# Spare products in the front, folds in three places, fewer weight remainders on GpSimd

**Trace summary.** The page is one execution under the profiler, slowest core; times in us unless marked ns, Lnnn a source line. Parts: engine busy times, 40 slices in busy tenths (PEclk is TensorE's granted clock), DMA queues, the critical chain, the costliest instruction groups (busy, mean ns, idle before and its releaser), DMA issues.

```text
span 463.8 us, 10401 instructions; the slowest of 8 cores (458.6 to 463.8 us)
## 1 busy us (share of the span) xinstructions
PE 434.3 (94%) x3513; PEld 414.1 (89%) x3513; DVE 312.9 (67%) x561; ACT 219.5 (47%) x486; POOL 151.2 (33%) x177
## 2 busy tenths in 40 slices
PE   5999999999999989899999898998979998999995
PEld 2998999899999989898888787997979998899995
DVE  1883886799867787344454459585788898867652
ACT  3951323377675332322444243265565655465541
POOL 1001010122211559570000001031499577427461
PEclk9799999999999999899999999999998999899999
DMA  7911011110314877253311374676567767686841
GB/s 206 326 51 48 0 47 46 47 47 1 138 32 153 249 248 253 102 174 115 114 48 55 140 254 154 220 226 191 190 221 261 240 212 253 216 267 224 281 139 52
DMA packets 22063, 72.35 MB, mean 156 GB/s; under 512 B 2936, under 2 KB 4476, under 8 KB 22012
## 3 DMA queue, kind: packets, MB, share of 16 engines
q1 hardware_dynamic: 21436, 70.97, 46.7%
q10 hardware_dynamic: 576, 0.72, 0.4%
HBM read 70.51 MB, written 1.17 MB: 155 GB/s over the span
## 4 chain that ended last, share of the span: by engine, by line
PE 56%; DVE 13%; DMA 10%; issue 9%; ACT 6%; POOL 5%; SPq 1%; DVEq 1%; POOLq 0%; ACTq 0%
PE ps L983 15%; PE ps L660 10%; DMA w_ring<-w_units 8%; PE ps L1003 7%; DVE w_lo L1684 3%; PE ps L1004 3%; POOL w_lo L1912 3%; ACT w_hi L1284 3%; DVE acc L1527 3%; PE ps L977 3%; PE ps L881 2%; PE ps L866 2%; PE ps L893 2%; PE ps L667 2%; PE ps L783 2%
## 5 line engine op out<-in xcount | busy, mean ns | idle before, releaser
L1684 DVE TENSOR_TENSOR w_lo<-w_ring,w_hi 128x1024 fp32r<-128x1024 f32 x45 | 70.9, 1588 | 28.4 <-ACT w_hi L1284 28.2
L1284 ACT CAST w_hi<-w_ring 128x1024 fp32r<-128x1024 f32 x67 | 69.1, 1046 | 34.2 <-DMA w_ring<-w_units 28.9
L1912 POOL TENSOR_TENSOR w_lo<-w_ring,w_hi 128x1024 fp32r<-128x1024 f32 x22 | 56.9, 2585 | 69.5 <-ACT w_hi L1284 49.3
L983 PE MATMUL ps<-xn,w_ring 128*128 128x144 f32 (+1 forms) x512 | 69.2, 294 | 1.6 <-DMA w_ring<-w_units 1.4
L1003 PE MATMUL ps<-h_scaled,w_hi 128*128 128x288 f32 x256 | 65.4, 343 | 4.8 <-POOL w_lo L1912 2.2
L1003 PE MATMUL ps<-hidden,w_hi 128*128 128x288 f32 x256 | 65.2, 346 | 4.0 <-POOL w_lo L1912 2.0
L983 PEld LDWEIGHTS ps<-xn,w_ring 128*128 128x128 f32 x512 | 65.8, 194 | 2.5 <-issue 2.1
L660 PE MATMUL ps<-x_hi,kv_hi 128*128 128x348 f32 (+1 forms) x192 | 63.8, 332 | 3.3 <-DVE x_lo L1404 3.1
L660 PE MATMUL ps<-x_hi,kv_lo 128*128 128x348 f32 (+1 forms) x192 | 62.4, 325 | 0.0
L660 PE MATMUL ps<-x_lo,kv_hi 128*128 128x348 f32 (+1 forms) x192 | 62.4, 325 | 0.0
L1004 PE MATMUL ps<-hidden,w_lo 128*128 128x144 f32 x256 | 58.4, 233 | 0.0
(11 more groups left out here) (283 smaller groups left out, 784.3 us busy)
## 6 DMA issues: line engine op xcount, KB each, us to landing
w_ring<-w_units SPq DMA_DIRECT2D x107, 512.0 KB, 4.5
x_raw<-x_t SPq DMA_DIRECT2D x7, 520.0 KB, 12.0
kv_raw<-w_kv SPq DMA_DIRECT2D x7, 512.0 KB, 3.3
w_over_a<-w_units SPq DMA_DIRECT2D x4, 512.0 KB, 5.7
kv_raw<-w_units SPq DMA_DIRECT2D x2, 512.0 KB, 3.3
x_res<-x_t SPq DMA_DIRECT2D x1, 576.0 KB, 4.4
w_over_hi<-w_units SPq DMA_DIRECT2D x1, 512.0 KB, 3.5
w_over_lo<-w_units SPq DMA_DIRECT2D x1, 512.0 KB, 5.3
```

The source lines that it names most:

```text
L983: done = mm(ps[:, bank, 0:wide], w(k), xn[:, k, NOWN - wide:NOWN], start=(k == 0), stop=(k == KD - 1))
L1284: nc.scalar.copy(sw_hi[m % NSPLIT][:, :], slot_of(n)).then_inc(hi_act, 1)
L1684: tensor(sw_lo[m][:, :], slot_of(n), sw_hi[m][:, :].bitcast(F32), ALU.subtract).then_inc(lo_dve, 1)
L1912: tensor(sw_lo[m][:, :], slot_of(n), sw_hi[m][:, :].bitcast(F32), ALU.subtract).then_inc(lo_pool, 1)
```

**Starting point.**

- time, median of 3: 465.96 us (464.46 to 468.62)
- the profiled execution, time / span of its slowest core: 465.31 / 463.8 us
- spans of the 8 cores: 458.6 to 463.8 us
- busy: TensorE / VectorE / ScalarE / GpSimd: 94% / 67% / 47% / 33%
- TensorE waits for GpSimd's w_lo, whole span: 4.1 us, 6 times
- TensorE waits for GpSimd's hidden: 1.9 us, 2 times
- TensorE waits for VectorE's x_lo: 3.1 us, 2 times
- w_lo on VectorE from the ring: 45, mean 1588 ns
- w_lo on GpSimd from the ring: 22, mean 2585 ns

**Computes.**

```python
xn = rmsnorm(x, norm1_g)
proj = xn @ w_in                       # b_a, c_a, x_a, qkv, z, beta, a, gate_a, gate_b
u, _ = causal_conv(c_a * x_a, buf_a, conv_a_w)
y_a = (b_a * u) @ w_a_out
o, S_new = gated_delta_rule(q, k, v, beta, g, S0, chunk)
o = rmsnorm(o, onorm_g) * jax.nn.silu(z)
mixed = jax.nn.sigmoid(gate_a) * y_a + jax.nn.sigmoid(gate_b) * (o @ w_b_out)
h = x + mixed @ w_o
f = jnp.square(jax.nn.relu(rmsnorm(h, norm2_g) @ w_up)) @ w_down
return rmsnorm(h + f, final_g), ...
```

**Modification.** It adds 8 products behind the first group of the first k/v row tile and 5 behind its third, on values that are there, into bank 7, which the first real user of that bank starts afresh. The three folds of h's squares, all at up unit 8 before, stand at up units 8, 14 and 20. GpSimd makes a remainder for every third unit from 50 to 56, as before, for every sixth from 57 to 83, and none from 84 (the first down unit) on: 6 in all instead of 22, and VectorE makes the others.

```diff
--- before.py
+++ after.py
@@ -72,6 +72,7 @@
 
 OP_AFTER = (20, 22)
 N_WARM = 3
+N_KEEP = (8, 5)
 
 
 
@@ -153,7 +154,7 @@
 KV_CUT = 2 * P
 O_BANK, OT_BANK = (6, 3), (7, 5)
 
-FOLD_AT = 8
+FOLD_AT = (8, 14, 20)
 OUT_PARTS = ((0, 5), (5, KD))
 N_SPARE = (12, 8)
 
@@ -540,7 +541,8 @@
     hi_at = lambda n: (hi_act, n - N_MIX + 1)
     lo_at, n_lo = {}, {}
     for n in range(N_MIX, NU):
-        e = lo_pool if n >= N_MIX + NSPLIT and n % 3 == 0 else lo_dve
+        at_row, at_up = N_MIX + NSPLIT <= n < N_MIX + KD + AHEAD, N_MIX + KD + AHEAD <= n < N_MIX + KD + TF
+        e = lo_pool if at_row and n % 3 == 0 or at_up and n % 6 == 0 else lo_dve
         n_lo[e] = n_lo.get(e, 0) + 1
         lo_at[n] = (e, n_lo[e])
     job_of = {(kind, i): n for n, (kind, i) in enumerate(JOBS)}
@@ -674,6 +676,10 @@
                     if k == KD - 1:
                         done.then_inc(ba_done, 1)
 
+            def keep(count):
+                for _ in range(count):
+                    mm(ps[:, 7, 0:GROUPS[0][1]], kvw_hi[:, 0, 0:P], x_hi[:, 0, 0:GROUPS[0][1]], start=True, stop=True)
+
             def front_products():
 
                 pe.wait_ge(set_up, 2)
@@ -685,9 +691,11 @@
                         pe.wait_ge(kvw_lo_done, 1)
                         pe.wait_ge(x_lo_done, 1)
                         kv_products(0, 0, 0, kv_bank(0))
+                        keep(N_KEEP[0])
                         pe.wait_ge(x_lo_done, 2)
                         for g in (1, 2):
                             kv_products(0, g, 0, kv_bank(g))
+                        keep(N_KEEP[1])
                         continue
                     if k == 2:
                         pe.wait_ge(kvw_lo_done, 2)
@@ -1949,10 +1957,11 @@
                         pool.wait_ge(hf_folded, d - 1)
                     tensor(hfsum[:, :], hfsq[:, 0, :] if d == 1 else hfsum[:, :], hfsq[:, d, :], ALU.add).then_inc(hf_folded, 1)
                 elif kind == "up":
-                    if i == FOLD_AT:
-                        for n, half in enumerate((4, 2, 1)):
-                            pool.wait_ge(*((h_folded, n) if n else (hsq_done, KD)))
-                            tensor(hsq[:, 0:half, :], hsq[:, 0:half, :], hsq[:, half:2 * half, :], ALU.add).then_inc(h_folded, 1)
+                    if i in FOLD_AT:
+                        fold = FOLD_AT.index(i)
+                        half = 4 >> fold
+                        pool.wait_ge(*((h_folded, fold) if fold else (hsq_done, KD)))
+                        tensor(hsq[:, 0:half, :], hsq[:, 0:half, :], hsq[:, half:2 * half, :], ALU.add).then_inc(h_folded, 1)
                     for pair in delayed(i // 2, UP_PAIRS) if i % 2 else ():
                         pool.wait_ge(hid_hi, pair + 1)
                         f = slice(2 * pair, 2 * pair + 2)
```

**Outcome.** The edit saved 2.0% of the run time.

The changed kernel takes 459.37 us, the median of 10 runs; the kernel before takes 468.03 us, the median of 10 runs. The ratio is 0.9797, with a 95% interval of 0.975 to 0.984: about 9.5 us less. In some executions of either kernel cores of one die are granted a lower clock, as cores 6 and 7 are in the profiled one of the changed kernel (0.92 and 0.94): a time here is the median of all runs, a ratio and the microseconds worked out from it leave out the runs that this lengthened, and the changed kernel's profile is read on cores 0 to 5.

A forecast was written before the change was run, and what follows sets the result against it. The prediction took TensorE, 94% busy, to set the time nearly everywhere, so gains come from its idle and half-clock time. Front 1.3, up stage 2.5 and down stage 1.2 sum to 5.0 us, giving 461.0 us, range 456.5 to 466.5 us.

The forecast's parts named there:

- likeliest class: Whole kernel: faster by over 1%, chance 0.50; within 1% had 0.44, slower by over 1% 0.06.
- Front: Kernel start: spare products run while TensorE waits for x_lo; with the clock whole, products finish earlier, taken as 1.3 us.
- Up stage: Up stage: folds one at a time and five fewer remainders on GpSimd cut TensorE's idle and low-clock time, saving 2.5 us.
- Down stage: Down stage: eleven remainders go from GpSimd to VectorE, slots free sooner, though last hidden pairs may be delayed; 1.2 us.
- VectorE's sum: On VectorE: 16 more remainders add 19.6 us; its 45, at 1.23 instead of 1.59 us, give some 16 us back.
- The strongest way to the other side: Up and down stages: VectorE does not speed up, TensorE waits for its remainders and hidden squares; ends at 468 us.

**Why the prediction was right, and where its sizes were off.**

The forecast was 461.0 us, 456.5 to 466.5 us; the kernel took 459.37 us, or 0.9797 (0.975 to 0.984) of the kernel before. The direction, the range and the likeliest class (faster by over 1%) held. The gain was forecast at 5.0 us, from 465.96 us, and measured at about 9.5 us, from 468.03 us. That the time came within 1.6 us of the forecast is in part luck: the kernel before, in more runs, took 2.1 us more than the forecast started from, and that hid part of the error in the gain.

The main cause of the gain is that GpSimd no longer makes 16 of its 22 weight remainders (w_lo, what a cast to w_hi leaves of the weights). With that alone the kernel took 0.9873 (0.9817 to 0.9929) of the time before, some 5.9 us, and with only the 11 of the down stage moved 0.9898 (0.9847 to 0.9949), where that stage shrank from 72.3 to 68.4 us, all of what the whole change gains in it.

Why so much: in these traces a subtraction with two inputs on GpSimd and one on VectorE do not run side by side. In the kernel before, VectorE's remainders took up to 3.44 us, and 1.52 us in the mean of the down stage, against a median of 1.23 us. 146 of its 360 remainders on the eight cores started while GpSimd ran a two-input operation, and they took 1.99 us in the mean; none of the other 214 took over 1.23 us. In the changed kernel they took 1.22 us in the mean of the down stage, none over 1.23 us on five of six cores, and TensorE's waits for remainders there fell from 2.9 to 0.5 us. The test of it: with all the down stage's remainders on VectorE, and on GpSimd 11 subtractions whose results nobody reads, the down stage went from 68.4 to 76.6 us, and the kernel took 0.9981 (0.9925 to 1.0038) of the time before: hardly anything of the gain was left. The Trainium skill, "SBUF — State Buffer", section "Who interferes with whom", says that a VectorE instruction with two SBUF inputs contends with a GpSimd instruction that reads SBUF, and that the pair of ports which they share is an exclusive lock. The trace agrees: a remainder that started 0.46 us into GpSimd's 2.29 us ended 1.08 us after it, nearly the 1.22 us that a whole one takes.

Step by step:

- **Front, 1.3 us forecast, 0.7 to 1.0 us seen there: nearly right, on most cores.** The idea was that spare products hold TensorE's clock at 2.4 GHz while x_lo (the remainder of x) arrives, and that x then limits. The clock over the first 20 us rose from 0.83 on all cores to 1.00 on four of the six read, 0.91 on one, and stayed at 0.83 on one, and the front ended about 1 us sooner. The forecast counted 24 products at the slower pace; the trace holds 21. With the spare products alone the front ended 0.8 us sooner and the timed ratio was 0.9934 (0.9903 to 0.9965), 3.1 us. The part beyond the front is open: the output projection started 1.7 us sooner in the whole change, but 0.6 us later with the spare products alone.
- **Up stage, 2.5 us forecast, 3.6 us measured; its reason was put in the wrong place.** The forecast set first the 4.1 us of GpSimd's three folds in a row (the sums of h's squares). With the folds alone spread, the stage went from 71.0 to 70.2 us and the time to 0.9985 (0.9944 to 1.0025). With the remainders of both stages moved and the folds left together it was 67.3 us, as in the whole change. With those of the up stage alone moved it was 68.5 us, and the time, 0.9957 (0.9907 to 1.0008), is not clear of noise by itself. The folds did cause the longest wait, of 2.4 us on one core, but without it waits for VectorE's remainders stayed (1.2 us, 1.0 us before).
- **Down stage, 1.2 us forecast, 3.9 us measured: this term was the one that was mis-sized.** The forecast took TensorE's two waits for GpSimd's remainders there, 1.0 and 1.6 us, and took part of them back because VectorE's longer queue might delay hidden (the input of the down stage). Those waits went, and the waits for hidden fell too, from 1.7 to 1.3 us. VectorE had no longer queue to speak of: on one core it was busy for 47.95 us with 21 remainders and for 48.63 us with 31, once GpSimd made none. TensorE's higher clock, 0.997 instead of 0.986, gave some 0.8 us.
- **VectorE's sum, 19.6 us added and some 16 us given back: right in kind, too large in size.** On core 5 its 45 remainders took 71.5 us before (1.59 us each) and its 61 took 80.8 us after (1.32 us each): 9.3 us more, so some 10 us came back, not 16. GpSimd still blocked some in the up stage. VectorE's busy share stayed near 67 to 69%. The forecast saw the longer remainders in the trace before and used them only to show that VectorE had room, not as a cost that TensorE had been paying.
- **The strongest way to the other side,** VectorE out of room at 468 us, did not come: TensorE's waits for VectorE's remainders fell in both stages, from 1.0 to 0.4 us and from 0.7 to 0.5 us.

What stays open: how the 3.9 us of the down stage split between VectorE being blocked and a remainder taking twice as long on GpSimd. The test shows that blocking, with what follows it, can cost more than that, but with VectorE carrying 11 remainders more than in the kernel before. With the remainders of both stages moved and nothing else, the down stage took 70.1 us, 1.7 us more than in the whole change or with those of the down stage alone, and that is open too. The parts multiply to 0.9934 x 0.9985 x 0.9873 = 0.9793, which agrees with the whole, 0.9797; their intervals are too wide to say more.

**What to carry to other kernels.**

Where one engine's operation has a median of 1.2 us and a maximum of 3.4 us, find out what ran on GpSimd in the long ones before calling GpSimd's work free: a half-busy GpSimd (35.18 of 72.5 us in the down stage before, on one core) can cost the engine beside it as much as it takes off it. Here VectorE was busy for 47.95 us with GpSimd's help and for 48.63 us without. The cheapest test is to add an operation of the same shape there that nobody waits for, and to look at the other engine's durations. A wait list names who came last; it doesn't show who made that one late.

**What was not expected of the hardware.**

- The block goes both ways, and who starts first decides whom it hits. A remainder that VectorE started while GpSimd ran no two-input operation never took over 1.23 us in the kernel before, even where GpSimd started one in the middle of it. GpSimd's own took 2.36 us at least and up to 3.46 us there, about one VectorE remainder more; over the eight cores the 51 that started during one of VectorE's remainders took 2.83 us in the mean, the other 125 took 2.42 us.
- TensorE's clock fell to the 1.2 GHz level in the front of all eight cores before (0.83 over the first 20 us), where it waited for x_lo two or three times, 3.1 to 4.4 us together and at most 3.4 us at once. 13 products that nobody reads, put into these waits, kept it at 2.4 GHz over the first 20 us on four of the six cores read in the changed kernel, and on two of eight where they were the only change; on core 5 of the changed kernel it was 0.83 as before.
- Eleven GpSimd operations of about 2.5 us each, whose results nobody reads, lengthened VectorE's busy time in the down stage of core 2 by 14.6 us (48.63 to 63.18 us) and that stage by 8.2 us (medians over the cores).
